# A scale for a linear recurrence, from reciprocals on VectorE to a square on ScalarE, in a two-block transformer kernel

## The chip, the cores and the metric

The kernel runs on one core of a Trainium2 chip. The metric is the time of one launch on the device, in microseconds (us), as the median of several runs. TensorE (PE in the profile) multiplies matrices, VectorE (DVE) and ScalarE (ACT) work on elements, GpSimd (POOL) does a little of that too, and SyncE (SP) issues the loads of the weights. Each engine has its own instruction order; they meet only at semaphores.

## The reference, cut to what matters

The reference is two transformer blocks in fp32 over 256 tokens with a model width of 1024. The second block has four mixers side by side, each 256 channels wide. One of them is a gated linear recurrence (the LRU); the change lies in it:

```python
def rg_lru_mixer(xr, gate, conv_w, conv_b, w_gates, b_gates, lam):
    xc = causal_dwconv(xr, conv_w) + conv_b
    ...
    r = jax.nn.sigmoid(...)
    i = jax.nn.sigmoid(...)
    log_a = (-LRU_C * jax.nn.softplus(-lam)) * r
    a = jnp.exp(log_a)
    b = jnp.sqrt(-jnp.expm1(2.0 * log_a)) * (i * xc)
    ...
    _, h = lax.associative_scan(combine, (a, b), axis=1)
    return h * jax.nn.gelu(gate)
```

What the scan adds at each token is `b`: the gated input `i * xc` scaled by the root of 1 - a². The other mixers are a short convolution, a forgetting attention with 4 heads (F), and a sparse attention with 4 heads and three branches each (S, W and C). Then each mixer's output is normalised, the four are joined and multiplied by `w_out`, and a gated feed-forward network ends the block.

## The kernel before, in words

Weights come in as panels of 128 x 1024 fp32 elements (512 KB) into six buffers named `raw`. ScalarE writes each panel's rounded part into `w_hi` (line 699), VectorE the rest into `w_lo` (line 1157); a product of two fp32 matrices is three matmuls of TensorE (lines 1819 to 1821). The splitters run ahead of TensorE by four panels: `split.ahead(m)` splits up to panel m + 4, and the calls stand in the order written out by hand.

The stretch around the change is the second block's attention. Its 16 heads and branches are worked in eight pairs, and the order on every engine is written out by hand in a loop over the pairs, with x from 0 to 7. In stage x each engine does this:

- TensorE makes the scores of the next pair (lines 2039 to 2043), transposes the probabilities of this pair (`turn`, lines 2053 and 2056, into PSUM banks), computes one chunk of the input projection that other mixers need (`fill`, 24 matmuls at lines 1819 to 1821), then multiplies the transposed probabilities with the values (`gather`, lines 2072 to 2079).
- VectorE adds the bias to the next pair's scores and takes the maximum (`scores`, lines 1355 and 1358), splits the next panel (line 1157), does a piece of the other mixers' work, then normalises the next pair's probabilities (`probabilities`, lines 1363 to 1377). TensorE's `turn` of the next stage waits for that.
- ScalarE splits the panel (line 699), computes the exponentials (line 839), copies the transposed probabilities out of PSUM (`ptb`, lines 847 and 849), and copies the chunk of the projection (`fill`, line 1011). Pieces of other mixers' work follow, some of which need another table of functions (ACT_TABLE_LOAD).

In stage 7 there is no chunk; TensorE goes from `turn` to the first of eight panels of the `w_out` product (`wout_panel`).

The LRU's elementwise work is put into these stages as such pieces. Ahead of the loop ScalarE has made `ra`, `ia` (the two sigmoids), the hyperbolic tangent of -log a in `yT[:, 0:2]`, and then a = exp(log a) in place in `ra`. With t for that tangent the kernel writes 1 - a² as 2 t / (1 + t): in stage 2 VectorE multiplies `ia` by `xc` (line 1672) and then overwrites `xc` with 1 + t (line 1675), in stages 3 and 4 it takes the reciprocal of `xc` in four pieces of 128 x 128 (line 1681, two pieces a stage), in stage 5 it makes 2 t times that (line 1684, which sets the semaphore `lru_w`). In stage 6 ScalarE takes the root (line 1116), and after the loop VectorE multiplies with `ia` and runs the scan.

Of the kernel before, what the change touches and what calls it, by code (L numbers as in the profile page):

```python
# [17 lines left out]
P = 128  # L18
SEQ = 256
TT = SEQ // P  # L20
# [109 lines left out]
def build(nc, I, out):  # L130
    f32, f32r, i32 = mybir.dt.float32, mybir.dt.float32r, mybir.dt.int32
    ALU, ACT = mybir.AluOpType, mybir.ActivationFunctionType
    mult, add, sub = ALU.mult, ALU.add, ALU.subtract
# [109 lines left out]
    def nth(name, k=0):  # L243
        return order[at[name]] + k

    ctx = ExitStack()
    with ctx:
# [3 lines left out]
        def sem(name):  # L251
            return ctx.enter_context(nc.semaphore(name))
# [98 lines left out]
        yT = free[:, 0:KC * SEQ].rearrange("p (a b) -> p a b", b=SEQ)  # L351
        xc = free[:, 8 * SEQ:10 * SEQ].rearrange("p (a b) -> p a b", b=SEQ)
        ra = free[:, 10 * SEQ:12 * SEQ].rearrange("p (a b) -> p a b", b=SEQ)
        ia = crow[:, 0:2, :]
# [42 lines left out]
        def s(name):  # L397
            if name not in S:
                S[name] = sem(name)
            return S[name]  # L400
# [117 lines left out]
        def lin(l, n=SEQ, a=0):  # L518
            return LIN[l % 2][:, a:a + n]
# [5 lines left out]
        def await_out(eng, l):  # L525

            eng.wait_ge(panel_used, outputs[l] + 1)

        def free_name(l):
            return "lin_free%d" % (l % 2)  # L530
# [77 lines left out]
        for n, (_, parts) in enumerate(panels):  # L608
            raised[n % RAW] += 16 * (len(parts) if parts else 1)
            raw_count.append(raised[n % RAW])  # L610
# [78 lines left out]
        def _(act):  # L689
            A = nc.scalar.activation  # L690
            line = Line(act, "act_step")
# [134 lines left out]
            for b in range(4):  # L826
                t, q = b // 2, b % 2
                v = KV_ACC[b][:, :].rearrange("p (h c) -> p h c", c=NOPE + MV)
# [6 lines left out]
            def exps(g):  # L835

                act.wait_ge(s("z_ready"), g + 1)
                for t, z in enumerate(z_parts(g)):
                    line(A(z, z, ACT.Exp, bias=pair(nm, g)[:, t:t + 1], accum_out=pair(den, g)[:, t:t + 1]), "e_ready")

            def pt_copy(g):

                act.wait_ge(s("pt_done"), g + 1)
                if g >= 2:
                    act.wait_ge(s("pv_done"), g - 1)
                if ALL[g][0] == "C":
                    line(A(ptb[0:NCMP, g % 2, 0:SEQ], turned(g)[0:NCMP, 0:SEQ], ACT.Copy), "pt_copied")
                else:
                    line(A(ptb[:, g % 2, :], turned(g)[:, 0:FW], ACT.Copy), "pt_copied")

            def pair_copy(a, b):

                if ALL[b][0] in "FC":
                    act.wait_ge(s("pv_done"), b + 1)
                    o = OUT[a]
                    line(A(yT[:, (o - 8) // 2, :], ps[7][:, SEQ * ((o // 2) % 2):SEQ * ((o // 2) % 2) + SEQ], ACT.Copy),
                         "o_hi")
# [149 lines left out]
            def fill(q):  # L1007
                l = L["fill"][q]
                split.ahead(outputs[l])
                await_out(act, l)  # L1010
                line(A(FILL_TO[q], lin(l), ACT.Copy), free_name(l))
# [54 lines left out]
            def y_square(n):  # L1066

                for x in range(2):
                    line(A(sq[:, Y_SQ[n] + x, :], yT[:, Y_ROWS[2 * n] + x, :], ACT.Square), "y_sq")

            def y_root(n):

                act.wait_ge(s("y_ss"), n + 1)
                line(A(yrms[:, 2 * n:2 * n + 2], YSUM[:, 2 * n:2 * n + 2], ACT.Sqrt, scale=1.0 / GROUP, bias=eps_c), "y_rms")

            def y_high(n):

                for x in range(2):
                    c = Y_ROWS[2 * n] + x
                    act.wait_ge(s("y_ready"), 2 * n + x + 1)  # L1080
                    line(A(mix_hi[:, c, :], yT[:, c, :], ACT.Copy), "y_hi")
# [4 lines left out]
            for x, (a, b) in enumerate(PAIRS):  # L1086
                more = x + 1 < len(PAIRS)
                q = FILL_AT.get(x)
                if x >= 1:
                    pair_copy(a - 2, a - 1)  # L1090
                if q is not None:
                    split.ahead(nth("fill", q))
                if more:
                    exps(a + 2)
                pt_copy(a)
                pt_copy(b)
                if more:
                    exps(b + 2)
                if x == 2:
                    act.wait_ge(s("o_hi"), NP1 + 2)  # L1100
                    y_square(0)
                if x == 6:
                    y_high(0)
                if q is not None:
                    fill(q)
                if x == 4:
                    y_root(0)
                    line(A(warm, eps_c, ACT.Exp))
                if x == 5:

                    line(A(lg, lg, ACT.Gelu_apprx_tanh), "lg_ready")
                    line.settle()
                    line(A(warm, eps_c, ACT.Exp))
                if x == 6:
                    act.wait_ge(s("lru_w"), 1)
                    line(A(yT[:, 0:2, :], yT[:, 0:2, :], ACT.Sqrt), "lru_sqrt")
# [32 lines left out]
        def _(dve):  # L1149
            V = nc.vector  # L1150
            line = Line(dve, "dve_step")
            stt = V.scalar_tensor_tensor
# [161 lines left out]
            for n, l in enumerate(L["kr"] + L["aq"] + L["ak"][0:3]):  # L1314
# [4 lines left out]
                         op0=mult, op1=sub), "lat_lo")  # L1319
# [6 lines left out]
            for b in (1, 0, 3, 2):  # L1326
                t, q = b // 2, b % 2
                v = KV_ACC[b][:, :].rearrange("p (h c) -> p h c", c=NOPE + MV)
# [92 lines left out]
            for c in range(KC):  # L1421
                if c == KC - 2:
                    dve.wait_ge(panel_used, nth("wo%d" % (KC - 1)) + 1)
                elif c % 2 == 0:
                    dve.wait_ge(s("wo_done"), c // 2 + 1)
                line(stt(out=xT[:, c, :], in0=ps[c // 2][:, SEQ * (c % 2):SEQ * (c % 2) + SEQ], scalar=mod[:, 2, c:c + 1],
                         in1=xT[:, c, :], op0=mult, op1=add), "x_ready")
# [87 lines left out]
            for c in range(KC):  # L1515
                line(stt(out=whole(c), in0=xT[:, c, :], scalar=gg[:, c:c + 1], in1=NRM, op0=mult,
                         op1=mult), "h_ready")
# [11 lines left out]
            for c in range(KC):  # L1529
                dve.wait_ge(s("h_ready"), 24)  # L1530
                line(stt(out=xT[:, c, :], in0=xT[:, c, :], scalar=vcol("g_final", c), in1=NRM2, op0=mult,
                         op1=mult), "x_ready")
# [51 lines left out]
            for h in range(FOX_HEADS):  # L1584
# [3 lines left out]
                         op0=sub, op1=add))  # L1588
                line(stt(out=dec[:, h, P:FW], in0=row, scalar=ccol[:, 4 + h:5 + h], in1=mask[:, P:FW],
                         op0=sub, op1=add), "dec_ready")  # L1590
# [6 lines left out]
            def decay_rates():  # L1597
# [11 lines left out]
                for k in (13, 11, 9, 7, 5, 3, 1):  # L1609
# [19 lines left out]
                     op1=mult), "kc_ready")  # L1629

            def y_total(n):
                dve.wait_ge(s("y_sq"), 2 * n + 2)
                line(V.tensor_tensor(sq[:, Y_SQ[n], :], sq[:, Y_SQ[n], :], sq[:, Y_SQ[n] + 1, :], add), "y_tot")

            def y_inverse(n):
                dve.wait_ge(s("y_rms"), n + 1)
                line(V.reciprocal(yrms[:, 2 * n:2 * n + 2], yrms[:, 2 * n:2 * n + 2]), "y_inv")

            def y_scaled(n):
                dve.wait_ge(s("y_fac"), n + 1)  # L1640
                for c in (Y_ROWS[2 * n], Y_ROWS[2 * n + 1]):
                    line(stt(out=yT[:, c, :], in0=yT[:, c, :], scalar=vcol("out_norm_2", c), in1=Y_FAC[n], op0=mult,
                             op1=mult), "y_ready")
# [13 lines left out]
            for x, (a, b) in enumerate(PAIRS):  # L1657
                more = x + 1 < len(PAIRS)
                if more:
                    scores(a + 2)  # L1660
                    scores(b + 2)
                if x == 3:
                    y_total(0)
                if x == 5:
                    y_inverse(0)
                if x == 6:
                    y_scaled(0)
                if x in FILL_AT:
                    split.ahead(nth("fill", FILL_AT[x]))
                if x == 2:  # L1670
                    dve.wait_ge(s("lru_sig"), 4)
                    line(V.tensor_tensor(ia, ia, xc, mult))
                    dve.wait_ge(s("lru_tanh"), 2)
                    line.settle()
                    line(V.tensor_scalar(xc, yT[:, 0:2, :], 1.0, None, add))
                if x in (3, 4):

                    for h in range(TT):
                        v = xc[:, x - 3, P * h:P * h + P]
                        line.settle()  # L1680
                        line(V.reciprocal(v, v))
                if x == 5:
                    line.settle()
                    line(stt(out=yT[:, 0:2, :], in0=yT[:, 0:2, :], scalar=2.0, in1=xc, op0=mult, op1=mult), "lru_w")
                if x in (5, 6):
                    c = x - 5
                    l = L["fill"][6 + c]
                    dve.wait_ge(s(free_name(l)), freed[l][1])
                    line(V.tensor_tensor(sx[:, c, 2:], sx[:, c, 2:], s_c[:, c, :], mult))
                    line.settle()  # L1690
                    conv(s_c[:, c, :], sx, 3, "sc_conv_w_2", None, c)
                if more:
                    probabilities(a + 2)
                    probabilities(b + 2)
                if x == 6:
                    y_low(0)
# [732 lines left out]
```

## Time and profile before

| | |
|---|---|
| median of 3 runs | 793.13 us (788.97 to 794.11) |
| the profiled execution's own time | 787.24 us |
| its span, from the first to the last instruction | 785.4 us |
| TensorE busy | 748.9 us, 95% of the span |
| VectorE busy | 560.1 us, 71% |
| ScalarE busy | 441.7 us, 56% |
| mean granted clock of TensorE | 0.985 of 2.4 GHz |

All rows come from the one profiled execution, so terms in them are to be set against 787.24 us; the median lies 5.89 us above that. TensorE is almost always busy over the whole span, but this is a mean over stages: in the stretch from about 500 to 600 us, which holds the attention of the second block, it waits for other engines again and again. The granted clock is given as a share of 2.4 GHz; it has two levels, 1.00 (2.4 GHz) and 0.50 (1.2 GHz), and a stretch with a value between them has some of each.

### The profile page before, as it was taken

The page shows a single profiled execution, that of the slowest core. Times are in us where ns is not written, and L with a number is a line of the kernel's source. Part 1 is how long each engine was busy: PE and PEld are TensorE (multiplying, and loading weights), DVE is VectorE, ACT ScalarE, POOL GpSimd, SP SyncE. Part 2 cuts the span into 40 slices and gives each one's busy share as a digit, 9 for nine tenths or more (in the row PEclk, how much of TensorE's full clock was granted, in tenths as well). Part 3 has the DMA queues.
Part 4 walks back from the last instruction along what each step waited for, and adds up shares of the span by engine and source line. Part 5 has one row for each costly group of instructions (what it writes and reads, how often), then busy time and mean ns, then how long its engine had stood idle before and what let it go on. Part 6 is the DMA issues. An engine that isn't in the chain of part 4 may idle for free.

```text
span 785.4 us, 14683 instructions
## 1 busy us (share of the span) xinstructions
PE 748.9 (95%) x5306; PEld 688.1 (88%) x5306; DVE 560.1 (71%) x1083; ACT 441.7 (56%) x839; POOL 62.3 (8%) x94
## 2 busy tenths in 40 slices
PE   3799999999999999999999999989899999999997
PEld 3699897899999899999999998877798999999997
DVE  3977449898797766666666797579776877776773
ACT  5327456665745654454554766477664645545452
POOL 8001012000446000000000002000000000000000
PEclk9899999999999999999999999899899999999999
DMA  9987796988797475665766575432054766666621
GB/s 296 344 225 244 195 234 201 282 267 270 238 314 217 140 209 174 199 187 167 203 187 162 124 200 165 122 96 93 28 161 119 223 200 182 181 194 185 177 90 55
DMA packets 186934, 148.25 MB, mean 189 GB/s; under 512 B 13662, under 2 KB 171296, under 8 KB 186872
## 3 DMA queue, kind: packets, MB, share of 16 engines
q1 hardware_dynamic: 183008, 143.61, 61.9%
q10 hardware_dynamic: 2232, 3.03, 2.0%
q0 software_dynamic: 1648, 1.00, 0.6%
q8 instruction: 28, 0.46, 0.2%
q14 instruction: 18, 0.15, 0.1%
HBM read 146.29 MB, written 1.36 MB: 188 GB/s over the span
## 4 chain that ended last, share of the span: by engine, by line
PE 86%; DVE 6%; ACT 5%; issue 2%; DMA 1%; POOL 0%; ACTq 0%; DVEq 0%; POOLq 0%
PE ps L2186 19%; PE ps L1819 15%; PE ps L1820 14%; PE ps L1821 14%; PE ps L2188 10%; DVE w_lo L1157 2%; ACT w_hi L699 1%; DMA arena<-in_x 1%; PE ps L2273 1%; PE ps L2165 1%; PE ps L2056 1%; PE ps L1867 1%; PE ps L1885 1%; PE ps L2078 1%; PE ps L2043 1%
## 5 line engine op out<-in xcount | busy, mean ns | idle before, releaser
L1157 DVE TENSOR_TENSOR w_lo<-raw,w_hi 128x1024 fp32r<-128x1024 f32 (+3 forms) x223 | 269.6, 1231 | 72.6 <-ACT w_hi L699 71.3
L2186 PE MATMUL ps<-h,w_hi 128*128 128x512 f32 x672 | 239.3, 396 | 0.0
L699 ACT ACTIVATE w_hi<-raw 128x1024 fp32r<-128x1024 f32 (+3 forms) x223 | 226.0, 1038 | 20.3 <-PE ps L1821 7.8
L2188 PE MATMUL ps<-h,w_lo 128*128 128x256 f32 x672 | 189.5, 282 | 0.0
L2186 PEld LDWEIGHTS ps<-h,w_hi 128*128 128x128 f32 x672 | 126.3, 188 | 28.6
L1819 PE MATMUL ps<-h,w_hi 128*128 128x256 f32 (+1 forms) x440 | 127.1, 289 | 3.6 <-ACT bias L1056 1.9
L2188 PEld LDWEIGHTS ps<-h,w_lo 128*128 128x128 f32 x672 | 126.2, 188 | 0.0
L1820 PE MATMUL ps<-h,w_hi 128*128 128x256 f32 (+1 forms) x440 | 124.0, 282 | 0.0
L1821 PE MATMUL ps<-h,w_lo 128*128 128x256 f32 (+1 forms) x440 | 123.8, 281 | 0.0
L1819 PE MATMUL ps<-g_hi,w_hi 128*128 128x256 f32 x352 | 98.6, 280 | 0.4 <-DVE g_lo L1476 0.4
L1820 PE MATMUL ps<-g_lo,w_hi 128*128 128x256 f32 x352 | 98.4, 280 | 0.0
L1821 PE MATMUL ps<-g_hi,w_lo 128*128 128x256 f32 x352 | 98.3, 279 | 0.0
L1819 PEld LDWEIGHTS ps<-h,w_hi 128*128 128x128 f32 (+1 forms) x440 | 83.4, 190 | 7.1 <-issue 5.3
L1820 PEld LDWEIGHTS ps<-h,w_hi 128*128 128x128 f32 (+1 forms) x440 | 83.5, 190 | 0.0
L1821 PEld LDWEIGHTS ps<-h,w_lo 128*128 128x128 f32 (+1 forms) x440 | 83.3, 189 | 0.0
L1819 PEld LDWEIGHTS ps<-g_hi,w_hi 128*128 128x128 f32 x352 | 66.2, 188 | 2.6 <-issue 0.7
L1821 PEld LDWEIGHTS ps<-g_hi,w_lo 128*128 128x128 f32 x352 | 66.1, 188 | 0.0
L1820 PEld LDWEIGHTS ps<-g_lo,w_hi 128*128 128x128 f32 x352 | 66.0, 187 | 0.0
L940 ACT ACTIVATE arena<-ps 128x256 f32<-128x256 f32 x44 | 16.8, 382 | 72.9 <-PE ps L2188 71.8
L1819 PE MATMUL ps<-mix_hi,w_hi 128*128 128x256 f32 x160 | 47.6, 298 | 1.2 <-DVE arena L1413 0.6
L1820 PE MATMUL ps<-mix_lo,w_hi 128*128 128x256 f32 x160 | 45.7, 286 | 0.0
L1821 PE MATMUL ps<-mix_hi,w_lo 128*128 128x256 f32 x160 | 45.6, 285 | 0.0
(357 smaller groups left out, 1090.3 us busy)
## 6 DMA issues: line engine op xcount, KB each, us to landing
raw<-in_w_in SPq DMA_DIRECT2D x53, 512.0 KB, 5.1
raw<-in_w_down SPq DMA_DIRECT2D x44, 512.0 KB, 4.3
raw<-in_w_gate_up SPq DMA_DIRECT2D x44, 512.0 KB, 4.0
raw<-in_w_ada SPq DMA_DIRECT2D x32, 512.0 KB, 4.8
raw<-in_w_gate SPq DMA_DIRECT2D x22, 512.0 KB, 4.0
raw<-in_w_up SPq DMA_DIRECT2D x22, 512.0 KB, 5.0
raw<-in_w_ada SPq DMA_DIRECT2D x32, 256.0 KB, 5.9
raw<-in_w_o SPq DMA_DIRECT2D x8, 512.0 KB, 5.0
```

Source lines behind the costliest of these rows:

```text
L699: A(w_hi[:, m % HL, 0:w], raw[:, n % RAW, 0:w], ACT.Copy).then_inc(hi_done, 1)
L940: line(A(g_part[:, j % 2, :], bank_of(f, j)[:, SEQ:512], ACT.Copy), "g_part")
L1157: V.tensor_tensor(w_lo[:, m % HL, 0:w], raw[:, n % RAW, 0:w], w_hi[:, m % HL, 0:w].bitcast(f32), sub).then_inc(lo_done, 1)
L1819: T.matmul(dst, stat[0], mov[0], start=start, stop=False, **kw)
L1820: T.matmul(dst, stat[0], mov[1], start=False, stop=False, **kw)
L1821: return T.matmul(dst, stat[1], mov[0], start=False, stop=stop, **kw)
L1867: ins = T.matmul(mod_sums_of(g)[:, c:c + WIDE], ada_acc(g)[:, c * P:(c + 1) * P], ones[:, 0:WIDE], start=True, stop=True)
L1885: ins = T.matmul(out_[:, x:x + WIDE], mod_acc[:, q % 2, i, at_:at_ + P], ones[:, 0:WIDE], start=(i == 0), stop=(i == 1))
L2043: ins = T.matmul(ps[g % 2][:, P:FW], q[:, P:SEQ], k[:, 0:SEQ], start=True, stop=True)
L2056: ins = T.transpose(turned(g)[:, b * P:(b + 1) * P], z_buf(g)[:, b * P:(b + 1) * P], ident[:, :])
L2186: T.matmul(bank[:, :], hi, h2[:, k, :, :].rearrange("p a b -> p (a b)"), start=(k == 0), stop=False, skip_group_check=True)
L2188: ins = T.matmul(bank[:, 0:SEQ], lo, h_hi[:, k, :], start=False, stop=(k == KC - 1), skip_group_check=True)
```

## The change

The changed kernel writes 1 - a² as t (1 + a²), with the same t and the same a. VectorE's addition in stage 2 and its four reciprocals in stages 3 and 4 are taken out. In stage 3, behind its copy of the chunk, ScalarE squares `ra` into `xc`; since `xc` is still read by the product with `ia`, it waits for that (`lru_in`). In stage 5 VectorE makes (a² + 1) t in one instruction of the same form and size as the one that stood there; the wait for the tangent moves there, and a wait for the square (`lru_a2`) is added.

```diff
@@ -1103,6 +1103,9 @@
                     y_high(0)
                 if q is not None:
                     fill(q)
+                if x == 3:
+                    act.wait_ge(s("lru_in"), 1)
+                    line(A(xc, ra, ACT.Square), "lru_a2")
                 if x == 4:
                     y_root(0)
                     line(A(warm, eps_c, ACT.Exp))
@@ -1669,19 +1672,11 @@
                     split.ahead(nth("fill", FILL_AT[x]))
                 if x == 2:
                     dve.wait_ge(s("lru_sig"), 4)
-                    line(V.tensor_tensor(ia, ia, xc, mult))
+                    line(V.tensor_tensor(ia, ia, xc, mult), "lru_in")
+                if x == 5:
                     dve.wait_ge(s("lru_tanh"), 2)
-                    line.settle()
-                    line(V.tensor_scalar(xc, yT[:, 0:2, :], 1.0, None, add))
-                if x in (3, 4):
-
-                    for h in range(TT):
-                        v = xc[:, x - 3, P * h:P * h + P]
-                        line.settle()
-                        line(V.reciprocal(v, v))
-                if x == 5:
-                    line.settle()
-                    line(stt(out=yT[:, 0:2, :], in0=yT[:, 0:2, :], scalar=2.0, in1=xc, op0=mult, op1=mult), "lru_w")
+                    dve.wait_ge(s("lru_a2"), 1)
+                    line(stt(out=yT[:, 0:2, :], in0=xc, scalar=1.0, in1=yT[:, 0:2, :], op0=add, op1=mult), "lru_w")
                 if x in (5, 6):
                     c = x - 5
                     l = L["fill"][6 + c]
```

Lines of the changed kernel from 1106 on have numbers 3 higher than before, and from the loop's end on 5 lower.

On VectorE in stage 2 there stood, from the split of the panel through the product with `ia` (which lies in `arena`, `xc` in `bias`) to the first head's probabilities:

```order
L1157 TENSOR_TENSOR w_lo<-raw,w_hi 128x1024
L1672 TENSOR_TENSOR arena<-arena,bias 128x512
L1675 TENSOR_SCALAR bias<-bias 128x512
L1363 RECIPROCAL small<-small 128x2
L1374 TENSOR_TENSOR small<-small,arena 128x2
L1377 TENSOR_SCALAR sq<-sq,small 128x128
```

and now there stands:

```order
L1160 TENSOR_TENSOR w_lo<-raw,w_hi 128x1024
L1675 TENSOR_TENSOR arena<-arena,bias 128x512
L1366 RECIPROCAL small<-small 128x2
L1377 TENSOR_TENSOR small<-small,arena 128x2
L1380 TENSOR_SCALAR sq<-sq,small 128x128
```

The addition between the product and the probabilities is gone. On VectorE in stage 3, between the split and the probabilities of the next pair (a C branch, in `zc`), there stood (stage 4 has the same two reciprocals in that place):

```order
L1157 TENSOR_TENSOR w_lo<-raw,w_hi 128x1024
L1681 RECIPROCAL bias<-bias 128x128 x2
L1363 RECIPROCAL small<-small 128x2
L1367 TENSOR_SCALAR small<-small 128x2
L1369 TENSOR_TENSOR small<-small 128x2
L1374 TENSOR_TENSOR small<-small,arena 128x2
```

and now there stands:

```order
L1160 TENSOR_TENSOR w_lo<-raw,w_hi 128x1024
L1366 RECIPROCAL small<-small 128x2
L1370 TENSOR_SCALAR small<-small 128x2
L1372 TENSOR_TENSOR small<-small 128x2
L1377 TENSOR_TENSOR small<-small,arena 128x2
```

The probabilities follow the split directly. On ScalarE in stage 3 the square comes between the copy of the chunk (line 1011) and the split of stage 4's panel (line 699), as this piece of the difference shows:

```order
 L839 ACTIVATE zc,small<-zc,small 128x15
 L1011 ACTIVATE arena<-ps 128x256
+L1108 ACTIVATE bias<-bias 128x512
 L699 ACTIVATE w_hi<-raw 128x1024
 L839 ACTIVATE sq,small<-sq,small 128x128
```

No table load came with it; the split and the exponentials of stage 4 stand behind it. TensorE's, GpSimd's and SyncE's orders are the same as before.

## Rows read from the trace of the kernel before

**Rows 1.** The page: busy time, share of the span, instructions of an engine.

```profile
PE 748.9 (95%) x5306; PEld 688.1 (88%) x5306; DVE 560.1 (71%) x1083; ACT 441.7 (56%) x839; POOL 62.3 (8%) x94
```

**Rows 2.** Chain that ended last, 480 to 620 us: start us, us, engine, output, line.

```profile
538.62 1.13 DVE w_lo L1157
539.75 0.87 DVE bias L1681
```

**Rows 3.** VectorE in order of time: start us, us, then idle before and its releaser.

```profile
527.92 0.69 DVE L1672 TENSOR_TENSOR arena<-arena,bias 128x512 f32<-128x512 f32 x1
528.71 0.43 DVE L1675 TENSOR_SCALAR bias<-bias 128x512 f32<-128x512 f32 x1
529.05 0.16 DVE L1363 RECIPROCAL small<-small 128x2 f32<-128x2 f32 x1
...
533.06 1.93 DVE L1681 RECIPROCAL bias<-bias 128x128 f32<-128x128 f32 x2
534.91 0.11 DVE L1363 RECIPROCAL small<-small 128x2 f32<-128x2 f32 x1
...
553.11 1.23 DVE L1157 TENSOR_TENSOR w_lo<-raw,w_hi 128x1024 fp32r<-128x1024 f32 x1 [0.96 <-ACT w_hi L699]
```

**Rows 4.** TensorE in order of time, stages 0 to 5.

```profile
519.84 0.88 PE L2056 MATMUL ps<-ident,sq 128*128 128x128 f32 x6
520.47 0.36 PE L1819 MATMUL ps<-h,w_hi 128*128 128x256 f32 x1
...
530.14 0.55 PE L2056 MATMUL ps<-ident,sq 128*128 128x128 f32 x3
530.90 0.55 PE L2056 MATMUL ps<-ident,sq 128*128 128x128 f32 x3 [0.21 <-DVE sq L1377]
531.21 0.36 PE L1819 MATMUL ps<-h,w_hi 128*128 128x256 f32 x1
...
536.41 0.39 PE L2053 MATMUL ps<-ident,zc 128*15 128x128 f32 x2
537.13 0.39 PE L2053 MATMUL ps<-ident,zc 128*15 128x128 f32 x2 [0.33 <-DVE zc L1377]
537.27 0.36 PE L1819 MATMUL ps<-h,w_hi 128*128 128x256 f32 x1
...
540.28 0.65 PE L2072 MATMUL ps<-ptb,arena 15*64 15x256 f32 x4
...
542.46 0.55 PE L2056 MATMUL ps<-ident,sq 128*128 128x128 f32 x3 [0.67 <-DVE sq L1377]
...
543.78 0.56 PE L1819 MATMUL ps<-h,w_hi 128*128 128x256 f32 x1
...
548.17 0.66 PE L2078 MATMUL ps<-ptb,arena 128*64 128x256 f32 x4
```

**Rows 5.** ScalarE in order of time, stages 3 to 6.

```profile
534.59 1.05 ACT L699 ACTIVATE w_hi<-raw 128x1024 fp32r<-128x1024 f32 x1
...
548.28 0.39 ACT L1011 ACTIVATE arena<-ps 128x256 f32<-128x256 f32 x1 [0.70 <-PE ps L1821]
...
549.97 0.64 ACT L1111 ACTIVATE arena<-arena 128x512 f32<-128x512 f32 x1
...
552.03 1.04 ACT L699 ACTIVATE w_hi<-raw 128x1024 fp32r<-128x1024 f32 x1
```

**Rows 6.** TensorE in order of time, stage 7 and the first `w_out` panel.

```profile
557.35 0.61 PE L2053 MATMUL ps<-ident,zc 128*15 128x128 f32 x2 [2.04 <-DVE zc L1377]
...
558.78 0.55 PE L1819 MATMUL ps<-mix_hi,w_hi 128*128 128x256 f32 x1
...
564.10 0.65 PE L2072 MATMUL ps<-ptb,arena 15*64 15x256 f32 x4
```

**Rows 7.** TensorE by single microseconds: stretch, length, busy (instructions), granted clock, DMA.

```profile
512.00:513.00 1.00, 0.00 (x0) 1.00 0.00 0
...
544.00:545.00 1.00, 1.00 (x7) 0.50 0.00 0
```

## The prediction

> **What bounds the kernel now.** I read the page first: TensorE is busy 95% of the span [rows 1], so an edit on VectorE can pay only where TensorE waits for VectorE. The change touches one stretch, the attention of the second block, so I took the chain of waits there next. It runs over the reciprocal of line 1681 in stage 4: the split at 538.62, the reciprocals from 539.75 [rows 2]. The reader is to see that the pieces of the LRU are not side work in these stages: VectorE's queue is in order, the probabilities stand behind the pieces, and TensorE's turn stands behind the probabilities. Then I read the three engines in order of time, stage by stage. TensorE's rows show its waits for VectorE: 0.21 us ahead of the second turn of stage 2, 0.33 us in stage 3, 0.67 us ahead of the first turn of stage 4 [rows 4], and 2.04 us ahead of the first turn of stage 7 [rows 6]. Last I took the granted clock, since it changes in this stretch: it is 0.50 at 544 us [rows 7].
>
> **What is taken off VectorE.** In stage 2 the addition starts at 528.71 and the next instruction at 529.05, so it holds the queue for 0.34 us; with the gap between the product's end, 527.92 + 0.69 = 528.61, and its own start, 0.10 us, which is the wait for that product, 0.44 us go [rows 3]. In stage 3 two reciprocals hold the queue from 533.06 to 534.91, 1.85 us [rows 3]; stage 4 has two more in the same place, another 1.85 us. Stage 5 keeps one instruction of the same form and size. In all 4.1 us of VectorE's queue go, all of them in front of probabilities.
>
> **What TensorE gets of it, stages 2 and 3.** Where both turns find their probabilities ready, as in stage 0, six transposes take from 519.84 to the chunk's start at 520.47, 0.63 us. In stage 2 the same takes from 530.14 to 531.21, 1.07 us [rows 4]. VectorE comes 0.44 us earlier, more than the 0.21 us that TensorE waits, so stage 2 can close up: a gain of 1.07 - 0.63 = 0.44 us. In stage 3 four transposes take from 536.41 to 537.27, 0.86 us; at the rate of stage 0 they would take 4/6 of 0.63, 0.42 us, so the gain is another 0.44 us [rows 4]. VectorE has 0.44 + 1.85 us more room by then, while TensorE comes 0.44 us earlier, so it is no longer VectorE that is late. What is late next in stages 2 and 3 is TensorE itself. The chunk of stage 4 then starts and ends 0.88 us earlier.
>
> **What ScalarE lets through, stages 4 to 6.** In stage 4 VectorE is 4.1 us ahead in all, TensorE's 0.67 us of wait there would go, and the clock might not fall behind it. The chunk of stage 5 takes from 543.78 to 548.17, 4.39 us, where that of stage 4 took from 537.27 to 540.28, 3.01 us at full clock [rows 4]; so up to 0.88 + 0.67 + (4.39 - 3.01) = 2.93 us stand at the end of the chunk of stage 5. But this much is not passed on. ScalarE copies the chunk of stage 4 when TensorE ends it (540.28), and from there has two table loads, a split, exponentials and copies to do, without a pause up to its next wait for TensorE: 0.70 us ahead of the copy at 548.28 [rows 5]. So that copy can come earlier by what the row of work starts earlier, 0.88 us, and by the wait, 0.70 us: 1.58 us. Behind it everything is one chain: the activation at 549.97 with a table load on each side, the split by ScalarE at 552.03 [rows 5], VectorE's split at 553.11, which had waited 0.96 us for it [rows 3], a convolution, the probabilities of stage 7, and TensorE's turn at 557.35, which had waited 2.04 us for them [rows 6]. VectorE is held to ScalarE's split in stage 5 as well, and so gains 0.88 us there; with its 0.96 us of wait it can follow 1.58 us at 553.11. TensorE then starts the first panel of `w_out` at 558.78 - 1.58, and from there works on its own. I take 1.58 us. The gain is bounded below by 0, since nothing in the path gets longer, and above by 2.93 us, if ScalarE were not the limit, short of a different clock.
>
> **What is added.** The square on ScalarE is not in the trace; the nearest row is the activation of the same 128 x 512 elements at 549.97, 0.64 us [rows 5]. I take 0.64 us, and its ends are 0.4 us, half the elements or so as in the copy at 548.28 (0.39 us), and 0.64 us. It stands in front of ScalarE's split at 534.59, which takes 1.05 us. That split would end at 534.59 + 1.05 + 0.64 - 0.44 = 535.84, while VectorE asks for it at 538.62 [rows 2] less what it gains by then, 1.85 us at most of it, so 536.77 or a little later: covered by some 0.9 us. If the cover goes, it costs 0.64 us at most, in a stage in which TensorE is no longer waiting for VectorE. The square's wait for the product in stage 2 is met some 5 us earlier (528.61 against 534.59). The new wait in stage 5 is for a square that ended 10 us before, and it costs nothing. Behind ScalarE's wait stand the split and the exponentials of stage 4; none is late by it.
>
> **The sum.** 787.24 - 1.58 = 785.66 us for a profiled execution. The median shown lies 5.89 us above that execution, and the change touches nothing that would explain it, so the forecast of the median is 793.13 - 1.58 = 791.55, say 791.5 us. That is 0.2% less, and within 1%, which is about what a measurement of this kernel can tell from no change.
>
> **Rivals.** One, the clock is kept in the first `w_out` panel. That panel takes from 558.78 to 564.10, 5.32 us [rows 6], against 3.01 us for 24 matmuls of that size at full clock [rows 4]: 2.31 us of the trace are the half clock. If TensorE does not fall there, 1.58 + 2.31 = 3.89 us go, 789.2 us. Against it: the wait of 2.04 us ahead of that panel does not shrink in my walk, as VectorE and TensorE are moved alike. For it: TensorE idled through the whole of 512 to 513 with the clock at 1.00 before and after, and the clock still fell behind a wait of 0.67 us [rows 4, 7], so the fall does not follow from one wait's length. The Trainium skill (TensorE: Matmul & The Clock Gate, Part 1) says that the gate's watch runs free of the kernel's start, so that one gap may cost in one execution and not in the next. The two gaps here agree with that; by it, this rival and the next could turn up with the same code, where by the rows alone the panel stays slow and the sum is 1.58 us. I give this 0.2.
>
> Two, slower than before. TensorE runs ahead of ScalarE by 2.93 - 1.58 = 1.35 us in stage 5 and has to wait there for copies of its transposes, and again for probabilities; the clock falls at this new gap and stays at 0.50 through the chunk of stage 6 and one `w_out` panel more than before. The chunk's 2.31 us are covered by the 2.04 us of wait ahead of stage 7 but for 0.27 us, and the second panel costs 2.31 us: -1.58 + 0.27 + 2.31 = +1.0 us, 794.1 us. It decides from the point where the half clock outlasts the first panel. For it is the new gap; against it, that the clock came back inside one chunk of stage 5 before. 0.1.
>
> Three, the gain stays inside the stretch: the turns do not close up, or ScalarE's row of work starts no earlier, so only the 0.70 us of wait goes, or nothing: 792.4 to 793.1 us. For it: TensorE's direct waits in stages 2 and 3 add up to 0.54 us only, not 0.88. 0.2. The same time would come if the change did not free VectorE at all, as when the square's wait held ScalarE; the order of the engines speaks against that.
>
> **How the numbers follow.** My forecast has 0.5. All four cases lie between 789.2 and 794.1 us. The three runs before lie from 4.2 us below their median to 1.0 above it, and a median of a few runs moves with them; the lower end gets most of that. The range is 786.5 to 795.0 us. Faster by over 1% is below 785.2 us, which asks for the first rival and a low set of runs: 0.04. Slower by over 1% is above 801.1 us: no case reaches it, 0.01. Within 1%: 0.95.
>
> **What would show it.** The profile after should have no wait of TensorE for VectorE in stages 2 to 4, turns of about 0.63 us (six transposes) ahead of the chunks, and a chunk of stage 5 at about 3.0 us if the clock holds; ScalarE without a wait for TensorE at its copy of that chunk; VectorE idle ahead of its split in stage 5, for ScalarE; a new wait of TensorE for ScalarE's copies ahead of the gather in stage 5; the wait ahead of the first turn of stage 7 still about 2 us; and the first `w_out` panel some 1.6 us earlier against the start of stage 0. It would be wrong if the square were seen in front of a late split, if stage 7's wait were gone, or if the time moved by more than 4 us with the same clock.

## The result, and the profile after

| | before | changed |
|---|---|---|
| median of 20 runs each | 789.1 us (786.71 to 794.14) | 786.61 us (784.47 to 791.03) |
| ratio to before, 95% interval | | 0.9959 [0.9941, 0.9977] |
| span of the profiled execution | 785.4 us | 788.1 us |
| VectorE busy in it | 560.1 us | 557.2 us |
| ScalarE busy in it | 441.7 us | 443.0 us |

The changed kernel is faster by 0.41%, 3.2 us of 789.1; that is also the difference of the means (790.43 and 787.22), while the medians are 2.5 us apart. The sign and the 1% were as forecast; the size was not: 1.58 us is 0.20%, and its ratio, 0.9980, lies outside the interval. That 786.61 lies in the forecast range of 786.5 to 795.0, by 0.11 us, says little: the 20 runs of before have a median 4.0 us below that of the three runs on which the range was built. The profiled execution of the changed kernel is one of its longer ones (789.89 us), because the clock fell in other places before the changed stretch was reached: the mean clock from 490 to 525 us is 0.76, against 0.92 in the profile of before. So the two traces are compared here from a common event on: the first transposes of stage 1 (519.84 before [rows 4], 526.50 after), 6.66 us later. I call the time from there to the first `w_out` matmul the stretch. Before it takes 558.78 - 519.84 = 38.94 us [rows 4, 6].

A word on the names: the prediction named TensorE's turns by the stage of VectorE that they wait for. The turns at 530.14, 536.41 and 542.46 stand in TensorE's own stages 3, 4 and 5, and the one at 519.84 in its stage 1.

VectorE after, in order of time; where lines are left out, the queue goes on with the work of before:

```profile
534.59 0.68 DVE L1675 TENSOR_TENSOR arena<-arena,bias 128x512 f32<-128x512 f32 x1
535.19 0.16 DVE L1366 RECIPROCAL small<-small 128x2 f32<-128x2 f32 x1
...
538.08 1.22 DVE L1160 TENSOR_TENSOR w_lo<-raw,w_hi 128x1024 fp32r<-128x1024 f32 x1
539.21 0.16 DVE L1366 RECIPROCAL small<-small 128x2 f32<-128x2 f32 x1
...
542.73 0.29 DVE L1358 CUSTOM_DVE_ANT_0 sq<-ps,bias 128x128 f32<-128x128 f32 x1 [1.30 <-PE ps L2038]
...
544.29 1.22 DVE L1160 TENSOR_TENSOR w_lo<-raw,w_hi 128x1024 fp32r<-128x1024 f32 x1
...
550.84 1.23 DVE L1160 TENSOR_TENSOR w_lo<-raw,w_hi 128x1024 fp32r<-128x1024 f32 x1 [1.59 <-ACT w_hi L699]
...
558.02 1.23 DVE L1160 TENSOR_TENSOR w_lo<-raw,w_hi 128x1024 fp32r<-128x1024 f32 x1
```

From the product to the probabilities it is now 535.19 - 534.59 = 0.60 us, against 1.13 before, and from the start of the split to the probabilities 1.13 us, where 1.85 us of reciprocals stood between [rows 3]. The room appears as idle time: 1.30 us of waiting for TensorE's scores at 542.73, and in stage 5 1.59 us of waiting for ScalarE's split.

TensorE after, in order of time, stages 1 to 6, with its waits in brackets:

```profile
526.50 0.87 PE L2051 MATMUL ps<-ident,sq 128*128 128x128 f32 x6
...
536.81 0.87 PE L2051 MATMUL ps<-ident,sq 128*128 128x128 f32 x6
537.44 0.36 PE L1814 MATMUL ps<-h,w_hi 128*128 128x256 f32 x1
...
542.64 0.61 PE L2048 MATMUL ps<-ident,zc 128*15 128x128 f32 x4
543.00 0.36 PE L1814 MATMUL ps<-h,w_hi 128*128 128x256 f32 x1
...
546.01 0.65 PE L2067 MATMUL ps<-ptb,arena 15*64 15x256 f32 x4
...
547.45 0.87 PE L2051 MATMUL ps<-ident,sq 128*128 128x128 f32 x6
548.08 0.36 PE L1814 MATMUL ps<-h,w_hi 128*128 128x256 f32 x1
...
552.11 0.81 PE L2073 MATMUL ps<-ptb,arena 128*64 128x256 f32 x3 [0.96 <-ACT ptb L849]
```

The turns have closed up: 536.81 to 537.44 is 0.63 us (1.07 before) and 542.64 to 543.00 is 0.36 us (0.86 before) [rows 4]. Less the 6.66 us of offset, the chunk of stage 3 starts 0.43 us earlier, that of stage 4 0.93 us, that of stage 5 2.36 us. Behind it TensorE has a wait that it did not have: 0.96 us for ScalarE's copies.

ScalarE after, in order of time, stages 3 to 6:

```profile
540.82 0.62 ACT L1108 ACTIVATE bias<-bias 128x512 f32<-128x512 f32 x1
541.34 1.05 ACT L699 ACTIVATE w_hi<-raw 128x1024 fp32r<-128x1024 f32 x1
...
546.12 0.38 ACT L1011 ACTIVATE arena<-ps 128x256 f32<-128x256 f32 x1
546.52 1.28 ACT L1074 ACT_TABLE_LOAD   x1
...
553.20 0.38 ACT L1011 ACTIVATE arena<-ps 128x256 f32<-128x256 f32 x1
...
556.94 1.05 ACT L699 ACTIVATE w_hi<-raw 128x1024 fp32r<-128x1024 f32 x1
```

The square takes 0.62 us, and the split behind it ends at 542.39, 1.90 us ahead of VectorE's use of it at 544.29. The copy of stage 5's chunk waits for nothing now (0.70 us before) and stands at 553.20 - 6.66 = 546.54, 1.74 us earlier than 548.28 [rows 5]; the split of stage 6 is earlier by 1.75 us.

TensorE after, stage 7 and the first `w_out` panel:

```profile
562.27 0.39 PE L2048 MATMUL ps<-ident,zc 128*15 128x128 f32 x2 [1.86 <-DVE zc L1380]
563.34 0.39 PE L2048 MATMUL ps<-ident,zc 128*15 128x128 f32 x2 [0.68 <-DVE zc L1380]
563.71 0.35 PE L1814 MATMUL ps<-mix_hi,w_hi 128*128 128x256 f32 x1
...
566.60 0.65 PE L2067 MATMUL ps<-ptb,arena 15*64 15x256 f32 x4
```

and its granted clock in single microseconds there (stretch, length, busy, clock, DMA):

```profile
549.00:550.00 1.00, 1.00 (x11) 1.00 0.00 0
...
564.00:565.00 1.00, 1.00 (x11) 1.00 0.00 0
```

The stretch takes 563.71 - 526.50 = 37.21 us, 1.73 us less than before. The panel takes 566.60 - 563.71 = 2.89 us, where it took 5.32 [rows 6]: 2.43 us, because it ran at full clock. That was the first rival.

### The profile page after: what moved, and what is told of

It reads as the page before. It is cut to its first block, busy times and chain, and to the rows that moved or that the text cites. A ratio compares the mean times of both kernels' runs of the same rounds, so it can differ in the third digit from the quotient of the medians.

```text
span 788.1 us, 14679 instructions
## 1 busy us (share of the span) xinstructions
PE 747.6 (95%) x5306; PEld 686.6 (87%) x5306; DVE 557.2 (71%) x1078; ACT 443.0 (56%) x840; POOL 63.8 (8%) x94
## 3 DMA queue, kind: packets, MB, share of 16 engines
HBM read 146.29 MB, written 1.36 MB: 187 GB/s over the span
## 4 chain that ended last, share of the span: by engine, by line
PE 87%; ACT 5%; DVE 4%; issue 2%; DMA 1%; POOL 0%; ACTq 0%; DVEq 0%; POOLq 0%
PE ps L2181 19%; PE ps L1814 15%; PE ps L1815 15%; PE ps L1816 14%; PE ps L2183 10%; ACT w_hi L699 1%; DVE w_lo L1160 1%; PE ps L2268 1%; DMA arena<-in_x 1%; PE ps L2160 1%; PE ps L2051 1%; PE ps L1880 1%; PE ps L1862 1%; PE ps L2073 1%; PE ps L2038 1%
## 5 line engine op out<-in xcount | busy, mean ns | idle before, releaser
L953 ACT ACTIVATE g_hi<-arena 128x256 fp32r<-128x256 f32 x44 | 18.4, 419 | 47.1 <-DVE arena L1477 47.1
```

The source lines that it names most:

```text
L953: line(A(g_hi[:, j % 2, :], hf[:, j % 2, :], ACT.Copy), "g_hi")
```

## The experiments

Two theories were set against each other. Theory A: the change takes 1.7 us off the stretch, as TensorE's turns close up as far as ScalarE lets them, and what is measured beyond that is TensorE running at half clock less often. Theory B: all 3.2 us are work taken off the path. Each experiment is of 10 to 12 executions against 33 to 35 of before on the same chip (the first comparison was 20 against 20). The stretch and the first panel are from each kernel's one profile (us); the clock is the mean granted clock over its runs.

| kernel | stretch | panel | ratio to before, interval | clock |
|---|---|---|---|---|
| before | 38.94 | 5.32 | | 0.9839, 0.9833, 0.9841 in three sets |
| changed | 37.21 | 2.89 | 0.9959 [0.9941, 0.9977] | 0.9841 |
| e1_change_again | 37.20 | 2.99 | 0.997 [0.9949, 0.9991] | 0.9849 |
| e2_change_awake | 37.65 | 2.90 | 0.9959 [0.9942, 0.9977] | 0.9891 |
| e3_before_awake | 38.61 | 3.00 | 0.9974 [0.9952, 0.9996] | 0.9873 |
| e4_change_back | 38.96 | 5.29 | 1.0003 [0.9978, 1.0028] | 0.9831 |
| e5_change_noroot | 35.29 | 2.99 | 0.9955 [0.9932, 0.9979] | 0.9856 |
| e6_before_noroot | 37.58 | 2.90 | 0.9993 [0.9968, 1.0018] | 0.9829 |
| e7_change_back4 | 37.18 | 2.90 | 0.9971 [0.9947, 0.9996] | 0.9843 |
| e8_before_again | 38.94 | 5.34 | 0.9995 [0.9973, 1.0018] | 0.9835 |
| e9_change_early | 35.36 | 2.90 | 0.9941 [0.9914, 0.9968] | 0.9871 |
| e10_before_early | 37.73 | 2.89 | 0.9985 [0.9964, 1.0007] | 0.9848 |
| e11_change_early_awake | 35.83 | 2.99 | 0.9939 [0.9913, 0.9964] | 0.9887 |
| e12_change_square2 | 37.19 | 2.89 | 0.9966 [0.9941, 0.999] | 0.9856 |

**The two kernels again.** e1 is the changed kernel and e8 the kernel before, with no edit.

> The changed kernel itself once more, for a second profiled execution and for the granted clock of every run. Theory A (the stretch from the first transposes of stage 1 to the first w_out matmul is shorter by 1.7 us as TensorE's turns close up as far as ScalarE lets them, and the rest of the measured 3.2 us is TensorE falling to half clock less often): the stretch takes 37.2 us within 0.3 (38.94 before), the first panel 2.9 or up to 5.3 us by the clock, ratio to before 0.994 to 0.998, and the mean granted clock over the runs is higher than that of the runs before by some 0.001 to 0.002. Theory B (the whole 3.2 us is work taken off the path): the stretch takes 35.8 us or less, and the mean clock is that of before.

> The kernel before itself, against itself, for the spread that the clock alone makes. Theory A: the ratio is 1 within 0.002, the stretch takes 38.6 to 39.2 us, the first w_out panel 2.9 or up to 5.3 us by the clock of that execution, and the runs lie on one line of time against mean granted clock (some 0.65 us for each 0.001).

Both stretches came back to 0.01 us, so the 1.73 us come again, and theory B's 35.8 us is out. Both profiles of before have the half clock in the chunk of stage 5, though, and e3 below shows that a part of the 1.73 us hangs on it. In e1's trace TensorE has the half clock in the chunk of stage 6, ahead of stage 7's wait, and not in the panel:

```profile
553.11 0.36 PE L1814 MATMUL ps<-h,w_hi 128*128 128x256 f32 x1
...
557.64 0.66 PE L2073 MATMUL ps<-ptb,arena 128*64 128x256 f32 x4
...
558.74 0.39 PE L2048 MATMUL ps<-ident,zc 128*15 128x128 f32 x2 [0.23 <-DVE zc L1380]
...
560.18 0.35 PE L1814 MATMUL ps<-mix_hi,w_hi 128*128 128x256 f32 x1
...
563.17 0.65 PE L2067 MATMUL ps<-ptb,arena 15*64 15x256 f32 x4
```

That chunk takes 557.64 - 553.11 = 4.53 us instead of 3.0, and only the wait behind it shrinks, to 0.23 us; the stretch is the same. In e8 the panel is at half clock as before:

```profile
562.31 0.61 PE L2053 MATMUL ps<-ident,zc 128*15 128x128 f32 x2 [2.04 <-DVE zc L1377]
...
563.74 0.55 PE L1819 MATMUL ps<-mix_hi,w_hi 128*128 128x256 f32 x1
...
569.08 0.65 PE L2072 MATMUL ps<-ptb,arena 15*64 15x256 f32 x4
```

The expected line of time against clock is there: a fit over the 115 runs of before (e8's 12 with them) gives 0.66 us for each 0.001 of mean clock. Against it the changed kernel's runs lie 1.0 us lower (standard error 0.24; the 20 runs) and 1.4 us lower (0.32; e1); those of e7 and e12, described below, whose stretches are as short, lie 1.9 and 1.5 us lower. The mean of e1's runs is 2.07 us below that of before's runs beside it, 786.31 against 788.38 (standard error 0.58); by the fit 0.68 of these go with the clock, 0.9849 against 0.9839.

**Queue time put back.** The edit to the changed kernel on VectorE:

```diff
-                    line(V.tensor_tensor(ia, ia, xc, mult), "lru_in")
+                    line(V.tensor_tensor(ia, ia, xc, mult))
+                    dve.wait_ge(s("lru_tanh"), 2)
+                    line.settle()
+                    line(V.tensor_scalar(xc, yT[:, 0:2, :], 1.0, None, add), "lru_in")
+                if x in (3, 4):
+                    for h in range(TT):
+                        line.settle()
+                        line(V.reciprocal(tot[:, P * h:P * h + P], ones[:, P * h:P * h + P]))
```

> The changed kernel with VectorE's queue time put back: the addition in stage 2 as before and the four reciprocals in stages 3 and 4, on a scratch tile that nobody reads; the square on ScalarE stays. Theory A: everything that was gained goes, the stretch from stage 1 to the first w_out matmul takes 38.7 to 39.3 us, and the ratio to before is 0.999 to 1.001. A rival (the gain comes from the new order on ScalarE or from shorter waits on VectorE's own semaphores): the ratio stays at 0.996.

As theory A said: 38.96 us and a ratio of 1.0003. The half clock came back too, the panel takes 5.29 us. So the gain comes from VectorE's queue time, and the new waits and the square cost the stretch nothing. In e7 only stage 4's reciprocals are put back (`if x == 4`, otherwise the same lines, without the addition).

> The changed kernel with VectorE's two reciprocals of stage 4 alone put back (1.85 us of its queue), on a scratch tile. Theory A: TensorE's turn of stage 5 comes later by 1 to 1.5 us and so does its chunk, but ScalarE's copy of that chunk was late anyway: the stretch from stage 1 to the first w_out matmul is 37.2 to 37.9 us, and the time that of the change, or up to 1 us more where the clock falls behind the new wait. A rival (each reciprocal counts by its own time): 38.2 us or more, half of the gain or more is gone.

The stretch is 37.18 us, that of the changed kernel: the removal in stages 2 and 3 is what is worth the 1.73 us. Stage 4's two reciprocals cost nothing then: the chunk of stage 5 starts 1.29 us later than in the changed kernel, but VectorE's wait for ScalarE's split in stage 5 shrinks from 1.59 to 0.20 us, and the split starts at the same time.

**ScalarE as the limit.** e5 (the changed kernel) and e6 (before) leave out the root of the first mixer's mean square, and with it two table loads:

```diff
-ACT.Sqrt, scale=1.0 / GROUP, bias=eps_c), "y_rms")
+ACT.Sqrt if n else ACT.Identity,
+                       scale=1.0 / GROUP, bias=eps_c), "y_rms")
...
                     y_root(0)
-                    line(A(warm, eps_c, ACT.Exp))
```

> The changed kernel with ScalarE's two table loads of stage 4 taken away: the root of the first mixer's mean square is left out (its mean square stands in its place), and the early load for the exponentials behind it goes too. Theory A (ScalarE's two loads in stage 4 are what holds back the rest of TensorE's gain): VectorE's split of stage 5 no longer waits 1.6 us for ScalarE, and the stretch from stage 1 to the first w_out matmul falls from 37.2 to 35.6 to 36.2 us. A rival (ScalarE is not the limit, the rest was never there): the stretch stays at 37.2 us within 0.3.

> The kernel before with the same root and the same two table loads left out. Theory A: VectorE with its reciprocals is the limit in stages 2 to 4, so little comes of it: the stretch falls from 38.9 to 38.4 to 38.9 us, and the change is then worth 2.6 to 3.2 us instead of 1.7. The rival: the stretch falls by as much as that of the changed kernel does.

The changed kernel's stretch falls by 1.92 us, to 35.29, a little more than expected; so the two table loads held back the rest. The kernel before was to fall by 0.5 us at most and fell by 1.36: a miss. In its trace the chunk of stage 5 runs at full clock, 3.0 us from 548.04, where before it took 4.39 us [rows 4]; the expectation had left the clock as it was. By these two profiles the change is then worth 37.58 - 35.29 = 2.29 us, more than 1.73, though less than the 2.6 expected.

In e9 to e11 no work is left out; ScalarE's split is called ahead of the loads, in the changed kernel (e9) and before (e10), and in e11 with the idle matmuls shown below as well:

```diff
+                if x in (4, 5):
+                    split.ahead(nth("fill", FILL_AT[x + 1]))
                 if x == 4:
                     y_root(0)
```

> The changed kernel with ScalarE's splits of stages 5 and 6 moved ahead of the table loads of stages 4 and 5; nothing else is changed and no work is left out. Theory A (what held back the rest of the gain was VectorE's waits for these splits behind the loads): VectorE's waits of 1.6 us in stage 5 go, and the stretch from stage 1 to the first w_out matmul falls from 37.2 to 35.3 to 36.3 us; ratio to before 0.993 to 0.997. A rival (ScalarE's amount of work in these stages is the limit, not its order): the stretch stays at 37.2 us within 0.3.

> The kernel before with the same two splits moved ahead of the table loads. Theory A: with the reciprocals in place VectorE waited 0.23 us for the split of stage 5 and 0.96 us for that of stage 6, so the stretch falls from 38.9 by 0.2 to 1.0 us (a little more where the half clock does not come in stage 5); the change is then worth 2.2 to 3 us on the stretch. The rival: no change of the stretch.

> The changed kernel with the splits moved and the idle matmuls of TensorE in stages 0 and 7 both. Theory A, with the clock as a term of its own: both gains add up, the first w_out panel takes 2.9 us, and the time is 1 to 2 us below that of the changed kernel with the moved splits alone, ratio to before 0.991 to 0.996. If the idle matmuls only fill time that the clock would not have cost: the same as without them.

e9's stretch is 35.36 us, 1.85 less than the changed kernel's, with ScalarE's amount of work unchanged. Its trace has ScalarE's split ahead of the load:

```profile
544.41 0.38 ACT L1011 ACTIVATE arena<-ps 128x256 f32<-128x256 f32 x1
544.69 1.05 ACT L699 ACTIVATE w_hi<-raw 128x1024 fp32r<-128x1024 f32 x1
545.76 1.28 ACT L1074 ACT_TABLE_LOAD   x1
```

and VectorE takes that split up with no wait:

```profile
547.47 1.20 DVE L1162 TENSOR_TENSOR w_lo<-raw,w_hi 128x1024 fp32r<-128x1024 f32 x1
```

So it was the order of ScalarE's queue, not the amount of its work. e10's stretch falls by 1.21 us, a little more than expected, and the change is worth 37.73 - 35.36 = 2.37 us of the stretch with the splits early. In the times less of this can be told. e10's median is 787.49 us against 787.02 for before, so its gain on the stretch is not seen there. e9's is 783.72 us and e11's 782.86, the lowest of all; the changed kernel did not run beside them, and the nearest run that did, e12 below, has 785.15, with a mean 1.4 us above e9's (standard error 0.8), which is not resolved. The 1 to 2 us that e11 was to gain on e9 are 0.9 in the medians and not resolved either; its panel had nothing to gain in these profiles (2.90 us in e9), and its stretch grew by 0.47 us.

**The clock held.** In e2 and e3 TensorE runs idle fp32 matmuls ahead of two turns:

```diff
+                if x in (0, 7):
+                    keep_awake(ps[2], 6 if x == 0 else 4)
                 turn(a)
```

> The changed kernel with idle fp32 matmuls of TensorE put where it waits for the probabilities in stage 0 (six) and stage 7 (four), into a PSUM bank that the transposes write next. Theory A: the clock stays full over the chunk of stage 0 and the first w_out panel, the panel takes 2.9 us in the profile, and the time is below the changed kernel's by 0 to 2.5 us; the spread of runs is smaller. Theory B: the clock has no part in it, and the time is the changed kernel's within 1 us.

> The kernel before with the same idle matmuls of TensorE in stages 0 and 7. Theory A: with the clock held alike in both, the changed kernel with idle matmuls is faster than this one by 1.7 us and at most 2.5 (the half clock in stage 5 may still come here); this one is faster than before by 1 to 3 us. Theory B: the gap between the two is 3.2 us, and this one takes the time of before.

Both panels run at full clock (2.90 and 3.00 us), both mean clocks rise, and both kernels gain: 784.62 us for the changed one, 785.81 for the one before. The gap between them is 1.2 us in the medians and 1.35 us in the means (standard error 0.52): well short of theory B's 3.2, and not told from 1.7. In the means e3 gains 2.1 us on before and e2 1.4 us on e1, with standard errors of 0.5 and 0.6; that the half clock costs the kernel before more is likely by this, not shown. Two expectations held only in part: the clock still fell in stage 0's chunk in e3 (4.29 us from 516.96 to 521.25), and e2's stretch grew by 0.44 us. Its four idle matmuls take 1.82 us, and the half clock in the chunk of stage 6 had used up the wait that they were to fill; in e11, where e9's early splits leave 0.21 us of it, they cost as much.

e3 shows something more. Its order from stage 1 to stage 6 is that of before, with the same waits of 0.67 and 0.31 us ahead of the chunk of stage 5, and yet that chunk ran at full clock, 549.71 - 546.71 = 3.00 us:

```profile
522.92 0.88 PE L2056 MATMUL ps<-ident,sq 128*128 128x128 f32 x6
...
545.56 0.55 PE L2056 MATMUL ps<-ident,sq 128*128 128x128 f32 x3 [0.67 <-DVE sq L1377]
546.41 0.55 PE L2056 MATMUL ps<-ident,sq 128*128 128x128 f32 x3 [0.31 <-DVE sq L1377]
546.71 0.36 PE L1819 MATMUL ps<-h,w_hi 128*128 128x256 f32 x1
...
549.71 0.65 PE L2078 MATMUL ps<-ptb,arena 128*64 128x256 f32 x3
```

ScalarE's copy of it then waits for nothing and stands at 550.58, 27.66 us behind the first transposes of stage 1, where it stood 548.28 - 519.84 = 28.44 us behind them before [rows 4, 5] and stands 553.20 - 526.50 = 26.70 us behind them in the changed kernel. So, by e3's one profile, of the changed kernel's 1.74 us at this copy 0.78 us come with VectorE's queue unchanged, once the clock does not fall in that chunk, and 0.96 us is what the change is worth without that fall. The stretches of e3 and e2, which have it in neither, are 38.61 - 37.65 = 0.96 us apart as well.

**The square twice.** In e12 ScalarE does the square two times, `line(A(xc, ra, ACT.Square))` and a settle ahead of the one that stands there.

> The changed kernel with its square on ScalarE done twice. Theory A (the square is covered: ScalarE's split behind it ended 1.9 us ahead of VectorE's use): the stretch stays at 37.2 us within 0.2 and the time at that of the change. A rival (ScalarE's queue in stage 3 is on the path): the stretch is longer by 0.6 us.

37.19 us: the square is covered.

## Why the prediction was wrong

- VectorE's queue: stage 2's addition was forecast at 0.44 us and measured 0.53 (1.13 less 0.60); the reciprocals of stage 3, 1.85 us, as forecast. e4 shows that this queue time carries the gain.
- TensorE's turns, 0.44 and 0.44 us, 0.88 together: measured 0.93 us at the chunk of stage 4.
- Up to 2.93 us at the end of stage 5's chunk, and ScalarE letting 1.58 through: measured 2.36 us at its start, 3.75 us at its last matmul, with the half clock gone (550.87 - 6.66 against 547.96), and 1.74 at ScalarE's copy. e5 and e9 show that the rest was waiting behind ScalarE's table loads. The 1.58 measured 1.73 to 1.75 in three profiles (changed, e1, e12). Its two terms, 0.88 us for the earlier row of ScalarE's work and 0.70 us for ScalarE's wait, measured 0.93 and 0.81; but the second is a price of the clock and not of VectorE's queue, as e3 had it back with that queue unchanged. The 1.85 us of stage 4 that the prediction counted as room were worth nothing (e7).
- The square: forecast 0.64 us with some 0.9 us of cover, measured 0.62 us with 1.90; e12 shows that it could be doubled.
- The wait ahead of stage 7: forecast still about 2 us, measured 1.86 in the profile of the changed kernel, but 0.23, 0.22 and 0.22 us in e1, e7 and e12.
- The step that failed is the clock's term in the sum, which was set to nothing. The prediction held the panel at half clock because "the wait of 2.04 us ahead of that panel does not shrink in my walk". In the profile of the changed kernel the wait was hardly shorter, 1.86 us, and the panel still ran at full clock: 2.43 us of that trace, where the sum had nothing. In e1, e7 and e12 the wait did shrink, as the chunk of stage 6 ran at half clock (4.53 us each) and took it up, and the panel ran at full clock as well. It ran at half clock in all three profiles that have VectorE's queue as before and no other edit to what runs there (before, e4, e8); of these executions e4's and e8's have a mean clock of 0.978, and before's has 0.985.
- Where the half clock fell went with the order in these seven profiles. In the three profiles with the panel at half clock the chunk of stage 5 was at half clock as well (4.39, 4.35 and 4.44 us), and in the four it was not; where it fell within the stretch in these (e1, e7, e12), it did so ahead of stage 7's wait for VectorE, which covers it: their stretches are 37.18 to 37.20 us, as without the fall. The longer queue alone does not decide it: e6 and e10, with ScalarE's work or order edited as well, and e3, with idle matmuls, have it too, and their panels took 2.90, 2.89 and 3.00 us. The first rival, with 0.2, had the panel right. The second had the new gap right (0.96 us in the changed kernel), and in e1, e7 and e12 also the half clock in the chunk of stage 6 and its cover; its further panels at half clock did not come in any of the four.

How much of the 3.2 us that is stays open in part. The runs at the lowest mean clock, 0.978, at 791.3 to 793.6 us, are 21 of 127 with the queue as before (before's three sets, e4, e8) and none of 56 with that of the change (changed, e1, e7, e12). On the average over runs the term is smaller than the 2.43 us of one panel: in e1's set it is about 0.7 us beside 1.4. Which runs without a profile had the panel at half clock is not recorded. The first comparison's 3.2 us also had a high median for before, 789.1 us, against 787.8, 788.1 and 787.0 in the three later sets: 8 of its 20 runs lie above 791.3 us, and 18 of the 103 later ones. With e1's 2.07 us beside it, a part of the 3.2 is likely chance in that set; the clocks of those 20 runs were not recorded, so how the 3.2 us divide there stays open. What makes the clock fall in one chunk and not in another is open as well. The Trainium skill (TensorE: Matmul & The Clock Gate, Part 1) says that the gate's watch is not tied to the kernel's start. That mean clocks of the kernel before run from 0.978 to 0.988 agrees with it, as does the chunk of stage 5, which behind the same waits ran at half clock before and at full clock in e3. That the panel went with the order in all seven profiles, at half clock in three and at full clock in four, suggests that the order weighs more than chance there; seven executions do not show it.

## What to carry to other kernels

An edit that frees one engine's queue is worth what the next engine in the chain can follow: read that engine's first wait behind the freed stretch, and move its long loads behind the work that others wait for. Where TensorE waits in short pieces, price the clock as a term of its own, with each chunk's time at both levels, and see whether a fall would be covered by a wait behind it; setting it to nothing because the wait ahead of it should stay is not safe.

## What the runs showed of the hardware

A fall of the clock is not tied to the length of one wait. In the profile of before a stretch idle through 512 to 513 us kept 1.00, while a turn with waits of 0.67 us and less was followed by 0.50 [rows 4, 7]; the same waits of 0.67 and 0.31 us were followed by a chunk at full clock, 3.00 us, in e3. After the change a wait of 1.86 us ahead of the first panel was followed by 1.00. A table load took 1.28 us and the next activation started 0.01 us behind its end (546.52 to 547.81 in the changed kernel), but its larger price was what stood behind it in ScalarE's queue: moving two splits ahead of the loads took 1.85 us off the stretch (e9).
